# A hybrid pooling and RWKV-7 layer on one Trainium2 core: one longer piece of projection inside each inverse level

## The chip, the cores and the metric

The kernel runs on one core of a Trainium2 chip, in float32. The metric is the device time of one execution in microseconds (us): the median over several executions. TensorE is called PE here, VectorE DVE, ScalarE ACT, GpSimd POOL and SyncE SP.

## The reference, cut to what matters

One layer over 4096 tokens of width 1024: an input projection of a normalised x, then two token mixers, gates, an output projection and a last RMS norm. The mixer that the change touches is the delta rule of RWKV-7:

```python
def step(state, inp):
    r_t, w_t, k_t, v_t, a_t, b_t = inp
    sa = jnp.einsum('bhij,bhj->bhi', state, a_t)
    state = (state * w_t[:, :, None, :]
             + sa[..., :, None] * b_t[..., None, :]
             + v_t[..., :, None] * k_t[..., None, :])
    y = jnp.einsum('bhij,bhj->bhi', state, r_t)
    return state, y
# 8 heads of 64; then y = group_norm(y) + bonus, gated,
h = h + gate[:, None, :] * (y @ w_out[l])
return rms_norm(h, final_gain)
```

## The kernel before

Pass 1 (to about 814 us) computes the pooling mixer. Pass 2 is the rest: 32 blocks of 128 tokens (n = 0 to 31), each of two chunks (j = 0, 1) of 64 tokens. Inside a chunk the delta rule is written with the inverse M of a unit triangular 64x64 matrix per head. Blocks run in pairs in a loop on each engine; block 0, 1, 30 and 31 are written out around it.

The inverse is built in LV = 5 levels, i = 0 to 4. Each level has, for each chunk, a product with AI (PE, `heads`, 16 records of 64x64), a mask on the result (DVE, `XV`, line 1409), a second product with the masked result, called the update here (PE, again `heads`), and a copy of it out of PSUM (ACT, `XX`, line 1147, in `take_inverse`). From level 1 on DVE also transposes the copied `XX` (line 1406). The first product of the next level waits for the copy of its own chunk (`xx_ready`), and the update waits for `XV` and for the transpose. A `let_through` (a semaphore instruction) stands ahead of each `heads`.

PE's order is written by hand. The projection of block n + 1 is cut into 34 slots of 4 float32 matmuls, each of which is 8 matmul records and 8 weight loads in the trace (line 871). `fill(k)` issues the next k slots. In `inverses`, two slots stand between the first product and the update of a level, and one behind the update; behind levels 2 and 3 the two halves of the output projection of block n - 1 follow (`out_half`, line 907, 8 records each). A level so has 3 slots, and after level 4 one slot more is issued, up to slot 18. Then `from_state(0)` (line 957), `low_rank` (line 881) and `solve(0)` (line 969), the product with the finished inverse. `solve(0)` waits for `R`, a copy by DVE (`take_r`, line 1390).

The other engines' orders are fixed as well. ACT after the copies of level 4: `residual_norm(n - 1)` (a Square over 1024 columns, line 1139, with its accumulator read, and two small activations, lines 1140 and 1141), then `take_group(n + 1, 2)`, `exp_low_rank(0)`, `take_u(0)`. DVE after the masks of level 3: `residual(n - 1, 0)` (line 1377, waits for the first output half), `shift(n + 1, 1)`, then level 4, `residual(n - 1, 1)`, a product on the gate (line 1467), `final_norm(n - 1)` (line 1382, waits for ACT's norm), `take_r(0)`:

```python
level(4)
if not first:
    residual(n - 1, 1)
s.wait(gsig_ready, 1)
s(nc.vector.tensor_tensor(rgate[:, :, :], rgate[:, :, :], rg[:, :, :], ALU.mult), rgate_ready)
if not first:
    final_norm(n - 1)

take_r(0)
```

Block 0 has no block behind it, so no output halves, no residual and no final norm (`first`); block 31 has none ahead (`ahead` is 0), so its fills issue nothing.

Of the kernel before, what the change touches and what calls it, by code (L numbers as in the profile page):

```python
# [118 lines left out]
def let_through(eng, gate):  # L119

    eng.sem_inc(gate, 1)
# [11 lines left out]
def half(e):  # L133
    return slice(HD * e, HD * e + HD)


def build(nc, A, out):
# [3 lines left out]
    with ctx:  # L141
# [531 lines left out]
        with ExitStack() as st:  # L673
# [147 lines left out]
            with nc.Block() as block:  # L821
# [29 lines left out]
                def _(pe):  # L851
# [59 lines left out]
                    def inverses(fill, other):  # L911

                        def heads(o, lhsT, rhs):
                            for p in range(NP):
                                for e in range(2):
                                    h = half(e)
                                    last = nc.tensor.matmul(o[h, p * HD:(p + 1) * HD], lhsT[h, p], rhs(h, p), start=True, stop=True)  # L920
                            return last

                        s.wait(bt_ready, 2)
                        for i in range(LV):
                            for j in range(NC):
                                if i:
                                    s.wait(xx_ready, NC * (i - 1) + j + 1)
                                else:
                                    s.wait(x1_ready, j + 1)
                                let_through(pe, pe_gate)  # L930
                                heads(bank[5 + j][:, 0:256], AI[j], lambda h, p: XX[j][h, 0, p]).then_inc(lx_ps.sem, 1)
                            fill(2)
                            for j in range(NC):
                                s.wait(xv_ready, NC * i + j + 1)
                                if i:
                                    s.wait(xt_ready, NC * (i - 1) + j + 1)
                                let_through(pe, pe_gate)
                                if i < LV - 1:
                                    heads(bank[2 + j][:, 0:256], XX[j][:, 1], lambda h, p: XV[j][h, p]).then_inc(xx_ps.sem, 1)
                                else:  # L940
                                    heads(bank[2 + j][:, 256:512], XV[j], lambda h, p: XX[j][h, 1, p]).then_inc(xx_ps.sem, 1)
                            fill()
                            if i in (2, 3):
                                other(i - 2)

                    def from_state(j):

# [46 lines left out]
                    def run(n, first, ahead, par):  # L994
# [38 lines left out]
                        for e in range(2):  # L1033
# [8 lines left out]
                            last.then_inc(bt_ps.sem, 1)  # L1042
                        fill(2)
                        inverses(fill, (lambda h: None) if first else out_half)
                        while ahead and m[0] < 18:
                            fill()
# [489 lines left out]
```

## Time and profile before

| | |
|---|---|
| median of 3 runs | 3216.43 us (3214.31 to 3218.39) |
| the profiled execution | 3215.58 us, of which the span is 3213.6 us |
| PE busy (matmul records) | 2969.5 us, 92% |
| DVE busy | 1577.1 us, 49% |
| ACT busy | 1093.5 us, 34% |
| mean granted TensorE clock | 0.95 |

Busy time counts the time in which at least one record of the engine runs. The ends of PE's matmuls are modelled, and neighbouring matmuls overlap, so the distance between two starts tells more than a duration.

### The profile page before, as it was taken

What the parts mean: (1) busy time and instruction counts of PE and PEld (TensorE: products, weight loads), DVE (VectorE), ACT (ScalarE), POOL (GpSimd) and SP (SyncE); (2) the same over time, 40 slices, a digit from 0 to 9 for tenths busy, and PEclk for the clock granted to TensorE, in tenths of its full rate; (3) what the DMA queues carried; (4) which work ended last, traced back from release to release, by engine and by line L of the source; (5) the groups of instructions that cost most, each with busy time, mean ns of one, the idle gap of its engine ahead of it and who ended that gap; (6) DMA issues with size and microseconds to landing.
All of it is one profiled execution on the core that took longest, in us unless ns stands there. A gap on an engine that the chain in (4) does not pass through costs nothing.

```text
span 3213.6 us, 75490 instructions
## 1 busy us (share of the span) xinstructions
PE 2969.5 (92%) x31105; PEld 2455.4 (76%) x31105; DVE 1577.1 (49%) x3123; ACT 1093.5 (34%) x2517; POOL 476.1 (15%) x626
## 2 busy tenths in 40 slices
PE   6999999999799999999999999999999999999996
PEld 3677777776687878878787778888777887787884
DVE  0211111112455656666665556666666655556664
ACT  1322333222233434333333333343333333333432
POOL 2111101110111111111111111111111111111110
PEclk9999999999899999999999999999999999999997
DMA  7423322222000000000000000000000000000000
GB/s 308 171 97 104 104 81 82 98 104 72 34 8 22 28 28 21 22 28 21 22 21 22 21 22 23 33 21 22 28 21 22 21 21 21 22 21 28 28 15 21
DMA packets 67742, 153.29 MB, mean 48 GB/s; under 512 B 4025, under 2 KB 37390, under 8 KB 65422
## 3 DMA queue, kind: packets, MB, share of 16 engines
q1 hardware_dynamic: 63134, 130.08, 11.3%
q0 software_dynamic: 1680, 11.01, 0.9%
q10 hardware_dynamic: 2656, 7.87, 0.6%
q8 instruction: 257, 4.21, 0.5%
q14 instruction: 15, 0.12, 0.0%
HBM read 98.61 MB, written 50.33 MB: 46 GB/s over the span
## 4 chain that ended last, share of the span: by engine, by line
PE 58%; DVE 10%; issue 4%; ACT 3%; DMA 0%; DVEq 0%; ACTq 0%; POOL 0%; POOLq 0%
PE bank L871 30%; PE bank L920 10%; PE bank L907 7%; DVE SM L1430 2%; DVE Y L1362 2%; DVE AI L1435 1%; PE bank L969 1%; PE bank L1019 1%; PE bank L957 1%; DVE mix L1315 1%; PE bank L895 1%; DVE XX L1437 1%; PE bank L881 1%; PE bank L900 1%; PE bank L888 1%
## 5 line engine op out<-in xcount | busy, mean ns | idle before, releaser
L871 PE MATMUL bank<-xT,w 128*128 128x128 f32 x8704 | 1151.1, 289 | 25.4 <-DVE bonus L1445 18.0
L871 PEld LDWEIGHTS bank<-xT,w 128*128 128x128 f32 x8704 | 1057.6, 199 | 60.8 <-DVE bonus L1445 21.4
L329 PE MATMUL bank<-xT,w 128*128 128x256 f32 x2048 | 451.1, 381 | 7.3 <-ACT xT L446 7.3
L329 PEld LDWEIGHTS bank<-xT,w 128*128 128x128 f32 x2048 | 391.7, 191 | 67.5 <-issue 14.2
L1147 ACT ACTIVATE XX<-bank 128x256 f32<-128x256 f32 x320 | 122.9, 384 | 825.0 <-PE bank L920 812.5
L1409 DVE TENSOR_TENSOR XV<-bank,level_mask 128x256 f32<-128x256 f32 x320 | 133.1, 424 | 325.2 <-PE bank L920 317.4
L1098 ACT ACTIVATE prev<-bank,vec 128x128 f32<-128x128 f32 x416 | 121.4, 371 | 349.8 <-PE bank L871 346.6
L907 PE MATMUL bank<-wo,Y 128*128 128x512 f32 x512 | 232.5, 597 | 4.6 <-DVE Y L1369 4.6
L355 PE MATMUL bank<-wo,yc 128*128 128x512 f32 x512 | 226.6, 596 | 0.9 <-DVE yc L645 0.9
L920 PEld LDWEIGHTS bank<-XX,AI 64*64 64x64 f32 x5120 | 174.8, 144 | 62.7 <-issue 53.8
L1257 POOL TENSOR_TENSOR rn<-kk 128x512 f32<-128x512 f32 x32 | 34.0, 1062 | 1235.5 <-DVE kk L1328 1235.5
L920 PE MATMUL bank<-XX,AI 64*64 64x64 f32 x5120 | 197.0, 230 | 1.7 <-DVE XX L1439 1.6
L1406 DVE STREAM_TRANSPOSE XX<-XX 128x256 f32<-128x256 f32 x256 | 107.4, 444 | 185.1 <-ACT XX L1147 185.1
L355 PEld LDWEIGHTS bank<-wo,yc 128*128 128x128 f32 x512 | 96.8, 192 | 111.6 <-issue 109.2
L907 PEld LDWEIGHTS bank<-wo,Y 128*128 128x128 f32 x512 | 93.3, 192 | 99.9 <-issue 93.6
L1030 PE MATMUL bank<-center,mix 128*64 128x64 f32 x1024 | 52.9, 281 | 107.5 <-DVE mix L1315 107.5
L920 PE MATMUL bank<-XV,XX 64*64 64x64 f32 x4096 | 148.2, 222 | 3.3 <-DVE XV L1409 3.2
L920 PEld LDWEIGHTS bank<-XV,XX 64*64 64x64 f32 x4096 | 130.7, 135 | 18.6 <-issue 3.7
L1315 DVE SCALAR_TENSOR_TENSOR mix<-bank,omu,prev 128x128 f32<-128x128 f32 x416 | 118.0, 341 | 39.1 <-ACT prev L1098 28.2
L1430 DVE TENSOR_TENSOR SM<-bank,gram_mask 128x512 f32<-128x512 f32 x128 | 88.5, 691 | 98.6 <-PE bank L1019 92.9
L1030 PEld LDWEIGHTS bank<-center,mix 128*64 128x64 f32 x1024 | 47.3, 189 | 113.8 <-DVE mix L1315 113.6
L618 DVE TENSOR_SCALAR gate<-gate 128x1024 f32<-128x1024 f32 x16 | 11.1, 694 | 245.2 <-ACT gate L464 245.2
(179 smaller groups left out, 3753.7 us busy)
## 6 DMA issues: line engine op xcount, KB each, us to landing
x_in<-in_x SPq DMA_DIRECT2D x16, 1024.0 KB, 7.6
xr<-in_x SPq DMA_DIRECT2D x32, 512.0 KB, 4.4
xt_dram<-xT SPq DMA_DIRECT2D x32, 512.0 KB, 8.7
h_dram<-xr SPq DMA_DIRECT2D x32, 512.0 KB, 2.6
xT<-xt_dram SPq DMA_DIRECT2D x32, 512.0 KB, 3.2
gate_row<-h_dram SPq DMA_DIRECT2D x32, 512.0 KB, 3.2
out<-gate_row SPq DMA_DIRECT2D x32, 512.0 KB, 2.6
w<-in_w_in POOLq DMA_DIRECT2D x8, 1088.0 KB, 9.8
```

What stands on the lines that cost most here:

```text
L329: last = nc.tensor.matmul(bank[t // 2][:, (t % 2) * T1:(t % 2 + 1) * T1], w1[:, k, t * P:(t + 1) * P], xT[:, k, :], start=(k == 0), stop=( ...
L355: last = nc.tensor.matmul(bank[6 + h][:, :], yc[:, k, j * P:(j + 1) * P], wo1[:, k, h * 512:(h + 1) * 512], start=(k == 0), stop=(k == PT ...
L871: last = nc.tensor.matmul(bank[b][:, q * P:(q + 1) * P], w2[:, k, (t0 + q) * P:(t0 + q + 1) * P], xT[par][:, k, :], start=(k == 0), stop=( ...
L907: last = nc.tensor.matmul(bank[(4, 7)[h]][:, :], Y[:, p], wo2[:, p, h * 512:(h + 1) * 512], start=(p == 0), stop=(p == NP - 1))
L920: last = nc.tensor.matmul(o[h, p * HD:(p + 1) * HD], lhsT[h, p], rhs(h, p), start=True, stop=True)
L1030: last = nc.tensor.matmul(bank[5][half(1 - e), o:o + HD], mix[:, 8 + p, j * C:(j + 1) * C], center[:, half(e)], start=True, stop=True)
L1098: nx(nc.scalar.activation(prev[:, t, 1:], src, ACT.Copy, scale=v("mu", t)), mix_in, hold=False)
L1147: s(nc.scalar.activation(XX[j][:, k].rearrange(flat), bank[2 + j][:, 256 * k:256 * (k + 1)], ACT.Copy), xx_ready, hold=False)
L1315: ins = nc.vector.scalar_tensor_tensor(out=mix[:, t], in0=bank[b][:, q * P:(q + 1) * P], scalar=omu[:, t:t + 1], in1=prev[:, t, 0:T2], op0 ...
L1406: s(nc.vector.transpose(XX[j][:, 1].rearrange(flat), XX[j][:, 0].rearrange(flat)), xt_ready, hold=False)
L1409: s(nc.vector.tensor_tensor(XV[j][:, :, :], per_head(bank[5 + j][:, 0:256]), level_mask[i][:, :].unsqueeze(1).broadcast_to([P, NP, HD]), A ...
L1430: s(nc.vector.tensor_tensor(SM[j][e].rearrange("p a b c -> p a (b c)"), bank[((2, 3), (4, 7))[j][e]][:, :].rearrange("p (a b) -> p a b", b=P),
```

## The change

In every level all three slots stand between the first product and the update, and none behind the update. The two output halves move from behind levels 2 and 3 to between the slots and the update of levels 3 and 4. What is computed, and the order of the slots among themselves, stay.

```diff
                                 heads(bank[5 + j][:, 0:256], AI[j], lambda h, p: XX[j][h, 0, p]).then_inc(lx_ps.sem, 1)
-                            fill(2)
+                            fill(3)
+                            if i in (3, 4):
+                                other(i - 3)
                             for j in range(NC):
                                 s.wait(xv_ready, NC * i + j + 1)
...
                                     heads(bank[2 + j][:, 256:512], XV[j], lambda h, p: XX[j][h, 1, p]).then_inc(xx_ps.sem, 1)
-                            fill()
-                            if i in (2, 3):
-                                other(i - 2)
```

## Rows read from the trace of the kernel before

**Rows 1.** The page: span, busy time by engine, chain that ended last.

```profile
span 3213.6 us, 75490 instructions
...
PE 2969.5 (92%) x31105; PEld 2455.4 (76%) x31105; DVE 1577.1 (49%) x3123; ACT 1093.5 (34%) x2517; POOL 476.1 (15%) x626
...
PE 58%; DVE 10%; issue 4%; ACT 3%; DMA 0%; DVEq 0%; ACTq 0%; POOL 0%; POOLq 0%
```

**Rows 2.** The chain in one block, level 1 on: start, us, what.

```profile
2055.12 1.08 PE bank L920 x32
2056.20 1.09 PE bank L871 x8
2057.29 1.08 PE bank L920 x32
2058.37 1.98 PE bank L871 x16
...
2077.68 1.08 PE bank L920 x32
2078.75 1.98 PE bank L871 x16
2080.74 0.61 PE bank L957 x16
2081.35 1.09 PE bank L881 x16
2082.44 0.29 issue
```

**Rows 3.** The timeline from an update to the next level: start, us, instructions.

```profile
2055.05 1.15 PE L920 MATMUL bank<-XV,XX 64*64 64x64 f32 x32
2055.78 0.85 ACT L1147 ACTIVATE XX<-bank 128x256 f32<-128x256 f32 x2 [4.18 <-PE bank L920]
...
2057.22 1.15 PE L920 MATMUL bank<-XX,AI 64*64 64x64 f32 x32
```

**Rows 4.** The timeline of block 31, which has no slots.

```profile
3154.01 0.38 ACT L1147 ACTIVATE XX<-bank 128x256 f32<-128x256 f32 x1 [6.37 <-PE bank L920]
...
3154.54 1.98 PE L920 MATMUL bank<-XX,AI 64*64 64x64 f32 x32
```

**Rows 5.** The timeline from the last update to `solve(0)`.

```profile
2077.61 1.15 PE L920 MATMUL bank<-XX,XV 64*64 64x64 f32 x32
2078.33 0.85 ACT L1147 ACTIVATE XX<-bank 128x256 f32<-128x256 f32 x2 [6.63 <-PE bank L920]
...
2079.08 1.05 ACT L1139 ACTIVATE junk<-gate_row 128x1024 bf16<-128x1024 f32 x1
...
2080.58 0.20 ACT L1141 ACTIVATE hstat<-hstat 128x1 f32<-128x1 f32 x1
...
2080.88 1.29 DVE L1382 SCALAR_TENSOR_TENSOR gate_row<-gate_row,hstat,fgain 128x1024 f32<-128x1024 f32 x1 [3.39 <-ACT hstat L1141]
...
2082.20 0.43 DVE L1390 COPY R<-bank 128x256 f32<-128x256 f32 x1
...
2082.73 0.68 PE L969 MATMUL bank<-R,XX 64*64 64x64 f32 x16 [0.29 <-issue]
```

**Rows 6.** The waits: who waited for whom, us in all, times, longest.

```profile
DVE gate_row L1382 <- ACT hstat L1141: 105.3, 32, 3.4
```

**Rows 7.** The chain behind `solve(1)` and into the next block.

```profile
2021.63 0.14 issue
2021.77 1.13 PE bank L895 x8
2022.90 7.15 PE bank L871 x64
2030.04 1.76 issue
```

**Rows 8.** Stretches: us, busy by engine, then clock, DMA share, GB/s.

```profile
2030.00:2034.00 4.00, 2.24 (x23) 1.45 (x24) 0.02 (x1) 2.15 (x6) 0.00 (x0) 1.00 0.41 135
2034.10:2038.40 4.30, 0.81 (x16) 0.62 (x12) 4.04 (x10) 0.21 (x1) 0.00 (x0) 0.91 0.00 0
2038.50:2047.80 9.30, 9.30 (x96) 8.77 (x96) 8.82 (x16) 2.16 (x4) 6.11 (x9) 0.50 0.01 2
```

**Rows 9.** The chain's slots at the low clock: start, us, what.

```profile
2042.30 3.71 PE bank L871 x16
```

## The prediction

> **What bounds the kernel now.** I read the page first. PE is busy 92% of the span, DVE 49%, ACT 34%, and the chain that ended last is mostly PE [rows 1]. So what PE spends between two starts is what counts, and the question is where PE waits. The second view is the chain through one block of the loop. Through the levels its pieces join without a gap: update 1.08 us, one slot 1.09, first product 1.08, two slots 1.98 [rows 2]. PE therefore waits for nobody in a level now. The first gap behind the levels stands just ahead of `solve(0)`, 0.29 us of "issue" [rows 2]. The third view, the timeline there, says what it is: PE waits for `R`, and `R` closes a chain on other engines that begins at the last update [rows 5].
>
> **What moves.** The change adds and removes no matmul. Blocks 1 to 30 each have 15 slots and two output halves in their levels, before and after. So the sum has two terms only: what PE gains or loses at the four boundaries between levels, and what happens to the wait ahead of `solve(0)`.
>
> **A slot's size.** At the end of a block 64 records take 7.15 us, so a slot of 8 takes 0.89 [rows 7]. In the levels one slot alone takes 1.09 and two take 1.98 [rows 2]: each run of slots costs 0.2 us beyond its slots, for the change from 64x64 tiles to 128x128 ones and back. Four runs per block vanish from behind the updates of levels 0 to 3.
>
> **Term 1, the four boundaries.** Before, the next first product starts 2.17 us after the update does (2055.05 to 2057.22) [rows 3]. Afterwards the one slot is in front of the update, and PE goes from the update straight to a wait for ACT's copy of chunk 0. The copy starts 0.73 us after the update (2055.05 to 2055.78), and both copies take 0.85 [rows 3]. One takes 0.38, and from its end to the next first product 0.15 pass where PE really waits (3154.01 + 0.38 to 3154.54, in the last block, which has no slots) [rows 4]. That gives 0.73 + 0.38 + 0.15 = 1.26 us. Chunk 1's copy ends at 0.73 + 0.85 = 1.58, and its product comes half of 1.08, or 0.54, behind the first, at 1.80: no second wait. Per boundary the level spends 1.26 + 0.89 in place of 2.17: 0.02 less, 0.08 per block. So nearly all of the 0.2 us for a saved run is spent on waiting for ACT. The 0.15 is uncertain: `R`'s copy ends at 2082.63 and `solve` starts at 2082.73, 0.10 later [rows 5]; with that a boundary gains 0.07. If the restarted product loses 0.05 more, it loses 0.03. Ends per block: 0.28 gained, 0.12 lost.
>
> At the boundaries behind levels 2 and 3 an output half also moves from behind the update to ahead of the next one. It stands beside slots on one side and a `heads` on the other before and after, so its length stays, and these boundaries count as the others.
>
> The masks and transposes of DVE are on no path. They have the slots as cover, which grow from 1.98 to about 2.87 us. In level 3 DVE now does the residual of half 0 and the shift only when the half is through, at the start of the update, and then has level 4's transposes and masks to do. PE issues level 4's product, three slots and half 1 meanwhile, over 6 us of work. Were that cover gone, the level would pay DVE's 2 us or so.
>
> **Term 2, the wait at `solve(0)`.** From the start of the last update (2077.61) other engines do this: ACT's two copies (from 2078.33), the Square (2079.08) and the statistics (the last starts at 2080.58), DVE's final norm (2080.88, 1.29), the copy `R` (2082.20, 0.43); then `solve(0)` at 2082.73 [rows 5]. That is 5.12 us from the update, and every link waits for the one before. The final norm waited for ACT's statistic 32 times, 105.3 us in all and at most 3.4, so nearly the same in every block [rows 6]. In these 5.12 us PE has now the update 1.08, two slots 1.98, `from_state` 0.61 and `low_rank` 1.09: 4.76, and waits 0.3 [rows 2]. The change takes one of the two slots away from here (slot 17 stays, slot 16 goes ahead of the update). The chain does not shorten: its start is the update, its first work the copies. The Square also waits for the residual of half 1, which comes later now: the half ends about as the update begins, DVE needs 0.7 us, and the Square can start only 1.47 us after the update (2079.08) anyway [rows 5]. So PE is ready 0.89 us earlier and waits 0.89 longer, 1.2 in place of 0.3. The slot that was cover here is paid in front of the update. Cost: 0.89 per block. Nothing excludes this; the lower end would be a chain that PE holds, no cost.
>
> **Can it be got back later?** Behind `solve(0)` all work of the block hangs on it. The next gap is 0.14 us ahead of line 895, and a 1.76 us gap at the loop's end that is there in every other block [rows 7]. At most the 0.14 could be absorbed, if ACT's chain there did not itself follow from the later `solve(1)`; it does. I take nothing, and keep 0.14 for the range.
>
> **The sum.** Blocks 1 to 30: 0.89 - 0.08 = 0.81 us, times 30 = 24.3. Block 0 has no norm behind its levels, so only term 1: -0.1. Block 31 has no slots; its halves cover the wait for the mask in place of the wait for the copy: within 0.3 of nothing, -0.1. Together 24.1 us. The profiled execution took 3215.58 us (span 3213.6 and 2 us around it), 0.85 below the median. From it 3239.7, from the median 3240.5; I say 3240.
>
> **Weight loads by the Trainium skill.** The 1.09 us of the lone slot against 0.89 says that a change of tile costs 0.2 us [rows 2, 7]. The Trainium skill ("TensorE: Matmul & The Clock Gate", section "The mechanism") says that a weight load overlaps matmuls in flight only where its group of rows differs. By that rule a full-height load behind half-height matmuls stands exposed, which agrees with the row, and saving four such changes alone would give 0.8 us per block. The row of the copy says that the wait takes it back.
>
> **Rivals.**
> - *The copies are hidden and `solve` is not held (faster).* If PE could go on at once behind an update, a boundary would take 1.08 + 0.89 = 1.97 against 2.17, 0.20 less; with `solve`'s wait unchanged, 4 x 0.20 x 32 = 25.6 us are gained: 3191. Its place is the chain from the last update to `solve(0)`; it decides once that chain is shorter than PE's remaining 3.9 us plus what the boundaries gain. Against it: `R` ends 0.10 before `solve` [rows 5], and the long wait of the final norm recurs [rows 6]. 0.06, with milder forms of it that still end faster.
> - *The wait is absorbed (same).* At a block's start PE is idle for 3.5 of 4.3 us, while DVE works [rows 8]. If that wait did not follow from `solve`, it would take up the 0.81: 3215. Against: the state, the last slots and DVE's next operands all come behind `solve`. 0.06.
> - *The clock falls.* That idle stretch of 3.5 us was followed by the clock's lower level, 1.2 instead of 2.4 GHz, for some 9 us; the 1.76 us wait at the loop's end was not (granted clock 1.00) [rows 7, 8]. The 1.2 us wait is shorter than both. If it did bring the clock down, the 16 records behind `solve` would take 3.71 instead of 1.98 [rows 2, 9], 1.73 x 30 = 52 us more: 3292. The Trainium skill ("TensorE: Matmul & The Clock Gate", section "A second HAM failure mode: psum-queue depth-cycling") tells of a kernel whose clock fell because of brief, frequent idling between groups of matmuls; that rule speaks for this rival, and nothing in this trace shows it. 0.06.
> - *A level waits for both copies.* Then a boundary is 1.58 + 0.15 + 0.89 = 2.62, 0.45 more, times 4 x 30 = 54 us, plus 27 of term 2: 3297. The code waits by chunk. 0.03.
>
> **How the numbers follow.** The forecast holds 0.79, its own range by the ends of term 1 and the 0.14: (0.89 - 0.28 - 0.14) x 30 = 14 to (0.89 + 0.12) x 30 = 30, so 3230 to 3247. I set 3230 to 3249; what it leaves out are the rivals, 0.2. A change of 0.2% or 6.4 us is about what this kernel's measurement can tell from none. Slower: 0.79 + 0.06 + 0.03 = 0.88, same 0.06, faster 0.06.
>
> **What would show it.** In the changed kernel's trace: update to next first product 1.26 us without a slot between; first product to update 0.89 longer; last update to `solve(0)` still 5.1 us, with 1.2 of it idle; a block 0.8 us longer; the clock at 1.00 behind `solve`. The prediction is wrong if the last update's distance to `solve(0)` shrinks, if the clock drops there, or if the boundary's restart is far from 1.26.

## The result and the profile after

The changed kernel takes 3242.74 us (median of 4 runs, 3240.35 to 3246.19) against 3216.49 us before (4 runs); the ratio is 1.0083, 95% interval 1.0065 to 1.0100, or 26 us more. Predicted were 3240, in a range of 3230 to 3249. Its profiled execution took 3240.35 us with a span of 3238.4, against 3215.58 and 3213.6: 24.8 us more.

The page first. The instructions are the same in number, PE and DVE are a little less busy, and nothing else stands out; compare [rows 1].

```profile
span 3238.4 us, 75490 instructions
...
PE 2954.9 (91%) x31105; PEld 2451.4 (76%) x31105; DVE 1567.4 (48%) x3123; ACT 1092.8 (34%) x2517; POOL 475.8 (15%) x626
```

The chain through one block answers to [rows 2]: start, us, what.

```profile
2068.28 1.08 PE bank L920 x32
2069.36 0.11 issue
2069.47 1.15 PE bank L920 x32
2070.62 2.88 PE bank L871 x24
...
2090.78 1.08 PE bank L920 x32
2091.86 1.09 PE bank L871 x8
2092.95 0.61 PE bank L956 x16
2093.57 1.09 PE bank L881 x16
2094.66 1.18 issue
2095.84 0.68 PE bank L968 x16
```

Between an update and the next first product there is now a gap of 0.11 us, and the 24 records of a level (its three slots) take 2.88 in one piece (before 1.98 and 1.09, [rows 2]). From the update of level 1 to the last update, with nine slots on the way in both kernels, it is 22.50 us (2068.28 to 2090.78); before it was 22.56 (2055.12 to 2077.68, [rows 2]). Ahead of `solve(0)`, now line 968, PE waits 1.18 us in place of 0.29.

The timeline of the same boundary and of the last update answers to [rows 3] and [rows 5].

```profile
2068.21 1.15 PE L920 MATMUL bank<-XV,XX 64*64 64x64 f32 x32
2068.94 0.85 ACT L1146 ACTIVATE XX<-bank 128x256 f32<-128x256 f32 x2 [4.17 <-PE bank L920]
...
2069.47 1.15 PE L920 MATMUL bank<-XX,AI 64*64 64x64 f32 x32
...
2090.71 1.15 PE L920 MATMUL bank<-XX,XV 64*64 64x64 f32 x32
2090.82 0.69 DVE L1376 TENSOR_TENSOR gate_row<-bank,gate_row 128x512 f32<-128x512 f32 x1 [5.26 <-PE bank L907]
2091.44 0.85 ACT L1146 ACTIVATE XX<-bank 128x256 f32<-128x256 f32 x2 [6.62 <-PE bank L920]
...
2092.19 1.05 ACT L1138 ACTIVATE junk<-gate_row 128x1024 bf16<-128x1024 f32 x1
...
2093.99 1.28 DVE L1381 SCALAR_TENSOR_TENSOR gate_row<-gate_row,hstat,fgain 128x1024 f32<-128x1024 f32 x1 [1.75 <-ACT hstat L1140]
...
2095.31 0.42 DVE L1389 COPY R<-bank 128x256 f32<-128x256 f32 x1
```

From update to first product 2069.47 - 2068.21 = 1.26 us, the copy starting 0.73 after the update. From the last update to the copy `R` it is 4.60 us, before 4.59 [rows 5]. The residual of half 1 now runs at 2090.82 to 2091.51, done 0.68 us before the Square starts.

Over the whole execution the wait of PE ahead of `solve` reads (the list of PE's groups; the last figure is idle time in us):

```profile
L968 PE MATMUL bank<-R,XX 64*64 64x64 f32 x1024 | 44.4, 226 | 39.4 <-issue 39.4
```

The same wait before (a line of the list of waits: us in all, times, longest):

```profile
PE bank L969 <- issue: 12.6, 32, 3.3
```

The difference, 26.8 us, is the size of the whole loss.

Last, the clock (a view of stretches: us, busy by engine, then granted clock, DMA share, GB/s). The stretch right behind `solve(0)` has the upper level, 2.4 GHz:

```profile
2096.50:2100.00 3.50, 3.50 (x65) 3.34 (x64) 2.44 (x4) 1.90 (x6) 1.04 (x1) 1.00 0.37 139
```

### The profile page after: what moved, and what is told of

It reads as the page before. It is cut to its first block, busy times and chain, and to the rows that moved or that the text cites. A ratio compares the mean times of both kernels' runs of the same rounds, so it can differ in the third digit from the quotient of the medians.

```text
span 3238.4 us, 75490 instructions
## 1 busy us (share of the span) xinstructions
PE 2954.9 (91%) x31105; PEld 2451.4 (76%) x31105; DVE 1567.4 (48%) x3123; ACT 1092.8 (34%) x2517; POOL 475.8 (15%) x626
## 4 chain that ended last, share of the span: by engine, by line
PE 57%; DVE 10%; issue 5%; ACT 3%; DMA 0%; DVEq 0%; ACTq 0%; POOL 0%; POOLq 0%
PE bank L871 29%; PE bank L920 10%; PE bank L907 7%; DVE SM L1429 2%; DVE Y L1361 2%; PE bank L968 1%; DVE AI L1434 1%; PE bank L1018 1%; PE bank L956 1%; DVE mix L1314 1%; PE bank L895 1%; DVE XX L1436 1%; PE bank L881 1%; PE bank L900 1%; PE bank L888 1%
## 5 line engine op out<-in xcount | busy, mean ns | idle before, releaser
L871 PE MATMUL bank<-xT,w 128*128 128x128 f32 x8704 | 1118.6, 287 | 25.2 <-DVE bonus L1444 17.8
L1376 DVE TENSOR_TENSOR gate_row<-bank,gate_row 128x512 f32<-128x512 f32 x64 | 44.3, 692 | 349.3 <-PE bank L907 349.3
```

The costliest lines, as they stand in the source:

```text
L871: last = nc.tensor.matmul(bank[b][:, q * P:(q + 1) * P], w2[:, k, (t0 + q) * P:(t0 + q + 1) * P], xT[par][:, k, :], start=(k == 0), stop=( ...
```

## The experiments

Ratios are to the kernel before, each with runs of it beside it on the same chip, with 95% intervals. "The wait at solve" is PE's idle time in all before the products with R, from the list of waits; it was 12.6 us before and 39.4 after. Line numbers shift by a few between kernels.

### Which part costs: the slot of level 4, the slots of levels 0 to 3, or the halves

**Levels 0 to 3 as changed, level 4 as before.**

```diff
-                            fill(3)
+                            fill(3 if i < LV - 1 else 2)
...
+                            if i == LV - 1:
+                                fill()
```

> The changed kernel, but level 4 keeps two slots ahead of its update and one behind; levels 0 to 3 and the output halves as changed. My theory (the loss is the longer wait at solve(0), term 2): the wait is back at 0.3 us, update to next first product stays at 1.26 us, and only term 1 is left, 0.08 us per block gained: 3214 us, ratio to before 0.999. Rival (the waits for the copies at the four boundaries are what costs): close to the changed kernel, 3240.

Measured 3215.27 us against 3215.50, ratio 1.0002 (0.9993 to 1.0011). Its wait at solve:

```profile
PE bank L970 <- issue: 12.6, 32, 3.4
```

The loss is gone and so is the longer wait. The 2.4 us of gain expected of term 1 are smaller than what these runs can tell. The traces point to it: from the first product of level 0 to the last update it is 31.81 us here and 31.88 before, as a mean of blocks 1 to 30. From the start of block 1's first product of keys (line 1019 before) to that of block 31, a block takes 73.59 us here and 73.68 before.

**Only level 4's slot moved.**

```diff
-                            fill(2)
+                            fill(2 if i < LV - 1 else 3)
...
-                            fill()
+                            if i < LV - 1:
+                                fill()
```

> The kernel before, with one edit: the slot behind the update of level 4 goes ahead of it. My theory: last update to solve(0) still takes 5.1 us with 1.2 of it idle, 0.89 us more per block: 3243 us, ratio 1.008. Rival (level 4 alone has nothing to do with it): 3216.

Measured 3246.13 us, ratio 1.0092 (1.0077 to 1.0108).

```profile
PE bank L970 <- issue: 39.3, 32, 3.3
```

This one slot gives the whole loss, and with it the whole wait.

**Only the output halves moved.** The slots stay as before; `other` goes ahead of the updates of levels 3 and 4.

```diff
                             fill(2)
+                            if i in (3, 4):
+                                other(i - 3)
...
                             fill()
-                            if i in (2, 3):
-                                other(i - 2)
```

> The kernel before, with the two output halves moved from behind levels 2 and 3 to ahead of the updates of levels 3 and 4, the slots left as they were. My theory: the halves have the same neighbours in kind, and the residual of half 1 is done 0.5 us before the Square can start, so nothing changes: 3216 us, ratio 1.000. Rival (the later residual delays the norm and with it solve(0)): last update to solve(0) above 5.1 us, and some 0.2 to 0.5 us per block, 3223 to 3231.

Measured 3216.25 us, ratio 0.9996 (0.9987 to 1.0005), wait at solve 12.6 us. The halves are free where they stand now.

### The wait at solve, made shorter and longer

**One slot ahead of level 4's update, three behind.**

```diff
-                            fill(3)
+                            fill(3 if i < LV - 1 else 1)
```

The two slots that level 4 no longer issues follow behind the update with slot 17, by the loop that fills up to slot 18.

> The changed kernel with one slot ahead of the update of level 4 and three behind it (slot 17 among them). PE then has 1.08 + 2.88 + 0.61 + 1.09 = 5.66 us of work between the last update and solve(0), more than the chain's 5.12. My theory: the wait is gone, 0.3 us per block less than before beside the 0.08 of term 1: 0.38 x 30 = 11 us, 3205, ratio 0.9965. Rival (the wait follows PE's work and doesn't go below 0.3): 3214.

Measured 3204.47 us, ratio 0.9966 (0.9954 to 0.9979).

```profile
PE bank L968 <- issue: 4.0, 2, 3.4
```

With more work of PE than the chain is long, nobody waits in blocks 1 to 30, and the kernel is 11 us faster than before.

**Four slots ahead, none behind.**

```diff
-                            fill(3)
+                            fill(3 if i < LV - 1 else 4)
```

> The changed kernel with slot 17 too ahead of the update of level 4 (four ahead, none behind). My theory: the chain of 5.1 us stands, all of it with 2.8 us of PE work, so the wait grows to about 2.3 us, and a block by another 0.89 us: 3269 us, ratio 1.016, with the clock at its upper level behind solve(0). Rival (a wait of 2.3 us brings the clock down): 1.7 us more in each block where it does, up to 3321.

Measured 3306.90 us, ratio 1.0279 (1.0265 to 1.0293): 64 us above the changed kernel, where the cover alone gives 27. The wait at solve is 71.6 us in all, as expected. The rest is the clock. The chain of this kernel at one `solve(0)`:

```profile
2125.46 1.10 PE bank L881 x16
2126.56 2.25 issue
2128.82 0.68 PE bank L968 x16
...
2129.50 3.60 PE bank L871 x16
```

and the stretches around it (granted clock is the number ahead of the last two):

```profile
2124.70:2127.00 2.30, 1.86 (x38) 1.53 (x33) 0.55 (x2) 2.04 (x7) 0.00 (x0) 1.00 0.00 0
...
2129.60:2132.80 3.20, 3.20 (x16) 3.20 (x16) 2.32 (x4) 1.83 (x6) 1.04 (x1) 0.50 0.52 165
2132.90:2140.00 7.10, 7.10 (x100) 6.03 (x99) 3.76 (x7) 5.04 (x10) 0.48 (x1) 1.00 0.16 61
```

Behind the wait of 2.25 us the two slots take 3.60 us in place of 1.98, at 0.50 of the clock, 1.62 us more. In the clock's record of this trace 26 of the blocks 1 to 30 have such a stretch behind `solve(0)`; in the changed kernel, with its wait of 1.18, none has one. 26 x 1.62 = 42 us and 0.89 x 30 = 27 us make 69, of 64 measured (63 between the two profiled spans). The 42 are somewhat too high, because the clock falls at a different moment in each block: from `solve(0)` to the state update (line 981) it is 3.86 us as a mean of blocks 1 to 30, in place of 2.59, which makes 38 us. So the rival that the clock falls is real at this place: behind a wait of 2.25 us it fell in most blocks, behind one of 1.18 in none. The slot ahead of the wait is gone too in this kernel; a kernel further down has the same order of slots without this wait, and tells the two apart.

### What PE waits for there

**R ahead of the final norm, in the changed kernel.** DVE's order alone is changed; PE's is that of the changed kernel.

```diff
+                        take_r(0)
                         if not first:
                             final_norm(n - 1)
-
-                        take_r(0)
```

> The changed kernel with DVE's copy R ahead of the final norm in DVE's order; PE's order as changed. If ACT's norm and DVE's final norm are what holds solve(0), R ends 1.2 us after from_state starts and last update to solve(0) falls from 5.1 to PE's own 3.9 us: 1.2 x 30 = 36 us less than the changed kernel, 3206, ratio to before 0.997. Rival (low_rank, the copies or ACT's other work hold solve(0)): 3242 as the changed kernel. A third: the wait turns up later, ahead of the state update, which needs ACT's copy of u: between the two.

Measured 3196.61 us, ratio 0.9937 (0.9924 to 0.9951). The timeline from the last update to `solve(0)`:

```profile
2071.77 1.15 PE L920 MATMUL bank<-XX,XV 64*64 64x64 f32 x32
...
2073.93 0.69 PE L956 MATMUL bank<-SV,LA 128*64 128x64 f32 x16
...
2074.74 0.42 DVE L1389 COPY R<-bank 128x256 f32<-128x256 f32 x1 [1.44 <-PE bank L956]
2075.20 1.28 DVE L1381 SCALAR_TENSOR_TENSOR gate_row<-gate_row,hstat,fgain 128x1024 f32<-128x1024 f32 x1
...
2075.64 0.68 PE L968 MATMUL bank<-R,XX 64*64 64x64 f32 x16
```

`R` is copied as soon as `from_state` is through, and `solve(0)` starts 3.87 us after the update. No product, copy or norm became shorter: only the place of one copy in DVE's queue. It settles what PE waited for. It also gains 10 us more than expected, of which 6 are left when the same kernel is measured again (below, 3200.56 us). The last block explains some: from its start to the end of the span it takes 72.0 us here, 74.7 in the changed kernel, and that was left out of the expectation. The rest was not traced to a cause.

**R first in both kernels, on the same chip.** The same edit in the kernel before, and the changed kernel with R first again.

> The kernel before with DVE's copy R ahead of the final norm. The 0.3 us ahead of solve(0) should go in blocks 1 to 30, and block 31, where solve(0) waits 3.5 us, gains too: 9 us and some 4: 3203, ratio 0.996. Rival (R first gives something of its own elsewhere): as fast as the changed kernel with R first.

> The changed kernel with R first once more, beside the kernel before with R first. If the change is bad only through the cover it takes from the chain ahead of solve(0), it is now worth its term 1, 0.08 us per block, 2 to 3 us less than the other. Rival (the moved slot costs something beside that chain): slower than the other.

Measured: the kernel before with R first 3201.91 us (3199.91 to 3204.90), ratio 0.9955 (0.9942 to 0.9969); the changed kernel with R first 3200.56 us (3196.26 to 3204.13), ratio 0.9952 (0.9938 to 0.9965). The change that costs 26 us costs nothing once `R` does not hang on the norm. Whether it then gains the 2.5 us of term 1 the times don't tell; in the traces a block takes 73.34 against 73.43 us.

**Four slots ahead, with R first.** The two edits together.

> Four slots ahead of the update of level 4, none behind, with R first. PE has 2.8 us between the last update and solve(0), and R should be done 2.3 us after the update, so nobody waits and the clock stays up behind solve(0). One run of slots less than the changed kernel with R first, 0.2 us per block: 3191. Rival (the loss of 90 us with four slots ahead has another source than this wait): far above 3200.

Measured 3219.68 us, ratio 1.0008 (0.9999 to 1.0017). It is 87 us below its twin without R first, so that loss was the wait at solve and what followed it. But it misses the 3191 by 29 us. PE reaches `solve(0)` 2.8 us after the update and does not wait there; the chain through the block says where it waits now:

```profile
2083.12 1.10 PE bank L920 x32
...
2084.53 1.15 ACT junk L1138 x2
2085.70 0.30 ACT hstat L1139
2086.02 0.21 ACT hstat L1140
2086.34 0.14 ACT prev L1097
...
2086.60 0.88 ACT prev L1097 x3
2087.48 1.03 ACT sig L1107 x4
2088.51 0.23 ACT UV L1153
2088.76 0.39 ACT UV L1154
2089.15 0.14 issue
2089.28 0.69 PE bank L981 x16
```

It is ACT's queue: norm, `prev`, `sig`, and only then the copy of u for which the state update (line 981) waits. In the waits:

```profile
PE bank L981 <- ACT UV L1154: 25.1, 32, 1.0
```

25 of the 29 us are this wait. The slot has been taken from a second chain that starts at the same update and reaches line 981 after 6.2 us (2083.12 to 2089.28). In the changed kernel with R first PE gets there 6.5 us after the update, so only some 0.3 us of cover were to spare. That ACT's queue is what holds it is read from the trace; no run changed ACT's order.

This kernel also settles what the clock fell for. PE's order is that of the kernel with four slots ahead, and the wait of 2.25 us is missing; the stretch behind line 981's start reads

```profile
2089.20:2093.00 3.80, 3.72 (x65) 3.61 (x66) 3.41 (x7) 3.08 (x10) 1.04 (x1) 1.00 0.49 183
```

and in the clock's record none of the blocks 1 to 30 has a low stretch from `solve(0)` to 4 us behind it. The missing slot alone does not bring the clock down; with the wait, it fell in 26 of 30 blocks.

### What PE waits for between two levels

Here ACT copies each result of levels 0 to 3 once more into a spare tile, ahead of the real copy. It was done to the first kernel of this section (levels 0 to 3 without a slot behind) and to the kernel before.

```diff
+                            if i < LV - 1:
+                                s(nc.scalar.activation(spare[:, j], bank[2 + j][:, 0:256], ACT.Copy), copy_extra, hold=False)
                             s(nc.scalar.activation(XX[j][:, k].rearrange(flat), bank[2 + j][:, 256 * k:256 * (k + 1)], ACT.Copy),
                               xx_ready, hold=False)
```

> The first kernel of the other set (levels 0 to 3 without a slot behind, level 4 as before), and in levels 0 to 3 ACT copies each result a first time into a spare tile ahead of the real copy. My theory (the boundary waits for ACT's copy, chunk by chunk): update to next first product grows by one copy, 0.39, and the second chunk by another 0.23, 0.62 us per boundary, 4 x 0.62 x 31 = 77 us: 3291. Rival (the boundary's 1.26 us is PE's own restart): 3214.

> The kernel before, with the same spare copies in levels 0 to 3. My theory: with a slot behind the update the first product comes 2.17 us after the update and the doubled copy would be done at 1.5 us for chunk 0 and 2.3 for chunk 1 (needed at 2.7): hidden, 3216 us, ratio 1.000. Rival (the spare copies cost ACT or DVE something elsewhere): above 3220.

Measured: 3256.27 us, ratio 1.0123 (1.0108 to 1.0139), without a slot behind; 3215.75 us, ratio 0.9994 (0.9985 to 1.0003), in the kernel before. So the moved slot was the cover of ACT's copies, and without it each copy lies open. The size was overestimated almost by a factor of two: 40 us in place of 77. The timeline of the first says why:

```profile
2070.94 1.15 PE L922 MATMUL bank<-XV,XX 64*64 64x64 f32 x32
2071.67 0.38 ACT L1151 ACTIVATE spare<-bank 128x256 f32<-128x256 f32 x1 [5.49 <-PE bank L922]
2071.95 0.38 ACT L1152 ACTIVATE XX<-bank 128x256 f32<-128x256 f32 x1
2072.21 0.39 ACT L1151 ACTIVATE spare<-bank 128x256 f32<-128x256 f32 x1
...
2072.47 1.23 PE L922 MATMUL bank<-XX,AI 64*64 64x64 f32 x32 [0.38 <-ACT XX L1152]
2072.48 0.40 ACT L1152 ACTIVATE XX<-bank 128x256 f32<-128x256 f32 x1
```

Copies with no wait between them start 0.26 to 0.28 us apart, though each lasts 0.38. The first product comes 1.53 us after the update, 0.27 later, not 0.39, and the second chunk adds 0.08 (the product takes 1.23 in place of 1.15).

## Why the prediction was right

**The forecast.** The mechanism and the place were right: 24 us forecast, 26 measured, and 24.8 between the two profiled executions. Of the two terms the large one came out as forecast, and the small one somewhat smaller.

**Term 1** was 0.02 us per boundary, from 2.17 to 1.26 + 0.89. The trace after has 1.26 (1.256 to 1.317 at the 120 boundaries of blocks 1 to 30), and the piece of 24 records costs one change of tile. Over the three boundaries behind levels 1 to 3 the gain is 0.04 us in every block (22.51 against 22.55 as means), so 0.014 per boundary in place of 0.02. The choice between 0.10 and 0.15 us from the end of the copy to the product was the one that mattered; the row of the last block, where PE waits for the same copy, was the right one [rows 4]. The kernel with levels 0 to 3 alone changed is no faster within 0.1%, as so small a term should be.

**Term 2** was 0.89 us per block. The wait went from 0.29 to 1.18, and in all from 12.6 to 39.4 us. Moving that one slot alone reproduces the loss, leaving it out removes it, and putting `R` ahead of the norm removes it in another way. The chain from the last update, 5.1 us, did not move in any kernel in which `R` stayed behind the norm and PE had less than that to do.

**What was got back later:** nothing. PE's waits behind `solve`, ahead of the products of lines 895 and 900, are 3.3 and 21.9 us in all, before 3.3 and 21.6.

**What it left out.** By the starts of block 1 and block 31 a block takes 74.53 against 73.68 us, 0.85 more where 0.81 was forecast: 1.3 us in all. The smaller term 1 is 0.7 us of it. The clock's record has the lower level for 242 us in blocks 1 to 30 and for 239 before, which may be the rest. Block 31, called -0.1, takes 1.2 us less. It too is of the size by which the low-clock stretch at a block's start differs from block to block. The causes were not tested.

**The rivals.** *Copies hidden, solve not held* fell with the first and the second kernel. *Absorbed* fell with the total. *A level waits for both copies* fell with the boundary's 1.26. *The clock falls* did not happen here, but the price given to it was nearly right where it did (1.73 us for the two slots, 1.62 measured in the block shown; 52 us in all, some 38 measured), and one slot more brought it in. It had been held off by the argument that a wait of 1.76 us at the loop's end left the clock up. That argument held at 1.2 us. The Trainium skill ("TensorE: Matmul & The Clock Gate", section "A second HAM failure mode: psum-queue depth-cycling") tells of a kernel whose clock fell because of brief, frequent idling. The kernel with four slots ahead agrees with it (0.50 behind the wait of 2.25 us), the changed kernel does not (1.00 behind 1.18).

**Weight loads.** The 0.2 us for a change of tile stands: the piece of 24 records takes 2.88 us, three slots of 0.89 and 0.2. Its saving is spent on the wait for ACT, as forecast. The Trainium skill ("TensorE: Matmul & The Clock Gate", section "The mechanism") says that a weight load overlaps matmuls in flight only where its group of rows differs. The 0.2 us agree with that; that an exposed weight load is what they consist of, no run here shows.

## What to carry to other kernels

Independent work between two steps is cover for the chain that starts at the first of them, so before a piece is moved, look at what starts at the instruction it stands behind, and at what closes that chain, however far down the program. Here the piece behind the last update covered a chain of ACT's norm, DVE's norm and one copy queued behind it; the cheaper cure was to put that copy ahead of the norm, which with the change gives ratios of 0.994 and 0.995 and without it 0.9955, no clear difference. And a removed cover shows the next chain: with `R` first, one slot more ran into ACT's queue.

## What the runs showed of the hardware that was not expected

- A wait of PE doubled costs more than double: behind 1.18 us the clock stayed at 1.00 in all 30 blocks, behind 2.25 us it stood at 0.50 in 26 of 30, and that made 27 us of lost cover into 64. With the same order of slots and no such wait (`R` first) it stayed up in all 30.
- ACT's copies of 128x256 out of PSUM (TensorE's result memory) take 0.38 us each, but back to back they start 0.26 to 0.28 us apart, so a second copy adds 0.27 us and not 0.38.
- PE restarts without a loss: after a wait for ACT the first product came 0.15 us after the copy's end, and the 32 records then took 1.15 us, as they do without a wait [rows 3].
